# Memory key and value projections with the memory rows stationary and the weight columns moving

### What is the reference?

```python
def memory_kv(mem, g_mem, w_k, w_v):
    m = rmsnorm(mem, g_mem)                       # (1, 256, 2048)
    k = jnp.einsum('bmd,de->bme', m, w_k).reshape(B, N_MEM, XA_HEADS, XA_HD)   # 4 heads of 512
    v = jnp.einsum('bmd,de->bme', m, w_v).reshape(B, N_MEM, XA_HEADS, XA_HD)
    return k, v

def cross_attention(h, mem_k, mem_v, w_q, w_o):
    q = jnp.einsum('btd,de->bte', h, w_q).reshape(B, T, XA_HEADS, XA_HD)
    s = jnp.einsum('bthd,bmhd->bhtm', q, mem_k) * (XA_HD ** -0.5)
    p = jax.nn.softmax(s, axis=-1)
    o = jnp.einsum('bhtm,bmhd->bthd', p, mem_v).reshape(B, T, D_MODEL)
    return jnp.einsum('btd,de->bte', o, w_o)

mk, mv = memory_kv(mem_prompt, g_mem[l], xa_w_k[l], xa_w_v[l])      # both are also outputs
x_prompt += cross_attention(rmsnorm(x_prompt), mk, mv, ...)
x_sample += cross_attention(rmsnorm(x_sample), cache_mem_k[l], cache_mem_v[l], ...)
```

### Which lines change?

The roles in the memory projections are exchanged: a block of 128 memory rows is stationary, and 512 weight columns move. A unit is now four blocks of the contraction for 512 output columns; four units make a group, which fills two banks with 128 rows by 512 columns each. The result comes out as rows, so ScalarE scales it by the rows' norm as it copies it, and only the keys are transposed (from rows to channels). The weights of these two projections are loaded as 1024 rows by 512 columns for each slot instead of 2048 by 256. The norm of the memory rows is now taken from the rows themselves by ScalarE, ahead of `x_q`. For the samples' scores, the hi and lo halves of all sample queries are stacked and transposed once into half rows (`q_rows`, 32 partitions by 1024), and one matmul of 512 columns with a stationary column that picks two partitions spreads a head. A score pass follows the splits of a later unit, the store of the values goes out in four parts, and the loader takes both weight slots of a group first, then its four key tiles, then the store.

```diff
         self.down = k == DK_
+        self.wide = name in ("mem_k", "mem_v")
         self.loops = slots // 2
         self.narrow = self.down or name == "gu1"
         self.per = 2 if self.down else 4
-        self.cols = NM if name in ("mem_k", "mem_v") else TT
...
-        ident_r = place("ident_r", [P, P], R32, R1)
-        qc_hi = place("qc_hi", [P, KT], R32, R1 + 4 * P)
-        qc_lo = place("qc_lo", [P, KT], R32, R1 + 4 * P + 4 * KT)
+        pick_row = place("pick_row", [32, 2 * NB], R32, R1)
+
+        q_hi = place("q_hi", [P, 8, 2, 2, NB], R32, SSQ0)
+        q_both = place("q_both", [P, 8, 2, 2, NB], F32, SSQ0)
+        q_rows = place("q_rows", [32, 1024], R32, LEVELS0)
...
+        def wide(v):
+            return flat(v).rearrange("p (k c) -> p k c", c=512)
...
+            elif ph.wide:
+                w = xk if ph.name == "mem_k" else xv
+                parts = [(wide(raw[:, r, :, :])[:, 4 * m:4 * m + 4, :], kview(w, 8 * j + 4 * m, 4, i * 512, 512))
+                         for m in range(2)]
...
+        def rows_wait(eng, v, g):
+            eng.wait_ge(acc_free, PH["mem_v" if v else "mem_k"].t0 + 2 * g + 2 + ACC_CREDIT)
+
+        def wide_products(pe, ph, g, u):
+
+            b, n = (ph.u0 + u) % 2, ph.u0 + 4 * g + u
+            t = ph.t0 + 2 * g
+            if u == 0:
+                pe.wait_ge(acc_free, t + 2)
+            pe.wait_ge(lo_split, n + 1 + LO_CREDIT)
+            hi, lo = wide(w_hi[b][:, :, :]), wide(w_lo[b][:, :, :])
+            for k in range(4):
+                for c in range(2):
+                    tok = slice(c * P, (c + 1) * P)
+                    for m, (v, w) in enumerate(((ow_hi, lo), (ow_lo, hi), (ow_hi, hi))):
+                        mm = pe.matmul(ps[:, (t + c) % 4, :], v[:, 4 * u + k, tok], w[:, k, :],
+                                       start=u == 0 and k == 0 and m == 0, stop=u == 3 and k == 3 and m == 2)
+            mm.then_inc(units_done, 1)
...
             for name, b0 in (("mem_k", 0), ("mem_v", NB // 2)):
                 ph = PH[name]
-                for j in range(2):
-                    load(sp, ph, 0, j)
-                if b0 == 0:
-
-                    sp.wait_ge(units_done, ph.u0 + UNIT_CREDIT)
-                for h in range(XH):
-                    if b0:
-
-                        W(sp, "s_dot", XH * (b0 - 1) + h + 1 + 2)
-                    key_cache(b0, h)
-                if b0:
-                    W(sp, "kv_copied", KT + 2)
-                    store_rows("mem_k", XD * (XH - 1), XD).then_inc(N["k_out3"], 16)
-                    sp.dma_start(vc[0][:, :, :], a["cache_mem_v"][0][0].rearrange("(m p) h d -> p m (h d)", p=P))\
-                      .then_inc(vc_landed[0], 16)
-                with sp.Fori(1, ph.loops) as i:
+                for g in range(4):
                     for j in range(2):
-                        load(sp, ph, i, j)
-                        for h in (2 * j, 2 * j + 1):
-
-                            W(sp, "s_dot", i * XH + (XH * (b0 - 1) + h + 1 + 2))
-                            key_cache(i + b0, h)
-                    if b0 == 0:
-
-                        W(sp, "kv_copied", i * 4 + 2)
-                        store_rows("mem_k", i * XD - XD, XD).then_inc(N["k_out"], 16)
+                        load(sp, ph, g, j)
+                    if b0 + g == 0:
+
+                        sp.wait_ge(units_done, ph.u0 + UNIT_CREDIT)
+                    for h in range(XH):
+                        if b0 + g:
+
+                            W(sp, "s_dot", XH * (b0 + g - 1) + h + 1 + 2)
+                        key_cache(b0 + g, h)
+                    if b0 + g:
+                        rows_wait(sp, (b0 + g - 1) // 4, (b0 + g - 1) % 4)
+                        if b0 == 0 or g == 0:
+                            store_rows("mem_k", XD * ((b0 + g - 1) % 4), XD).then_inc(N["k_out"], 16)
+                        else:
+                            store_rows("mem_v", XD * (g - 1), XD).then_inc(kv_out, 16)
+                    if b0 and g == 0:
+                        sp.dma_start(vc[0][:, :, :], a["cache_mem_v"][0][0].rearrange("(m p) h d -> p m (h d)", p=P))\
+                          .then_inc(vc_landed[0], 16)
...
-                    W(sp, "kv_copied", 2 * KT + 2)
-                    store_rows("mem_v", 0, D).then_inc(kv_out, 16)
+                    rows_wait(sp, 1, 3)
+                    store_rows("mem_v", 3 * XD, XD).then_inc(kv_out, 16)
...
                     pe.wait_ge(m_taken, i * 4 + u + 1)
-                    pe.wait_ge(m_squared, i * 4 + u + 1)
                     pe.wait_ge(mt_ready, i * 4 + u + 1)
                     for c in range(2):
                         mm = turn(ps[:, W4 + u % 2, c * P:(c + 1) * P], mt[u % 2][:, c, :])
                     mm.then_inc(N["m_turned"], 1)
                     products(pe, ph, i, u, act_hi, act_lo)
             pe.wait_ge(m_taken, KT + 2)
-            sum_squares(3, NM)
-
-
-            for name, b0 in (("mem_k", 0), ("mem_v", NB // 2)):
-                ph = PH[name]
-                with pe.Fori(0, ph.loops) as i:
-                    for u in range(4):
-                        products(pe, ph, i, u, ow_hi, ow_lo)
-
-                        W(pe, "qc_split", i + b0 + 1)
-
-                        W(pe, "s_dot", i * 4 + (4 * b0 + u + 1))
-                        for d in range(4):
-                            for m, part in enumerate((qc_lo, qc_hi)):
-                                mm = pe.matmul(ps[:, 4 + u % 2, d * P:(d + 1) * P],
-                                               part[:, 4 * u + d:4 * u + d + 1].broadcast_to([P, P]), ident_r[:, :],
-                                               start=m == 0, stop=m == 1)
-                        mm.then_inc(N["s_qb"], 1)
-
-                        pe.wait_ge(acc_free, i * 4 + (ph.t0 + u + 1 + ACC_CREDIT))
-
-                        W(pe, "kv_copied", i * 4 + (4 * b0 + u + 1))
+
+            def spread_query(n):
+
+                W(pe, "s_dot", n + 1)
+                h = n % XH
+                mm = pe.matmul(ps[:, 4 + n % 2, :],
+                               pick_row[:, NB * (h // 2) + n // XH:NB * (h // 2) + n // XH + 1].broadcast_to([32, P]),
+                               q_rows[:, (h % 2) * XD:(h % 2 + 1) * XD], start=True, stop=True)
+                mm.then_inc(N["s_qb"], 1)
+
+            for n in range(2 * KT):
+                wide_products(pe, PH["mem_v" if n >= KT else "mem_k"], n // 4 % 4, n % 4)
+                if n == 0:
+                    pe.wait_ge(q_halved, 2)
+                    for k in range(8):
+                        mm = turn(ps[0:32, 6 + k // 4, (k % 4) * P:(k % 4 + 1) * P],
+                                  q_both[:, k, :, :, :].rearrange("p f m b -> p (f m b)"))
+                    mm.then_inc(q_turned, 1)
+                else:
+                    if n == 1:
+                        pe.wait_ge(q_kept, 1)
+                    spread_query(n - 1)
+                if n % 4 == 0 and 4 <= n <= KT:
+
+                    g = n // 4 - 1
+                    rows_wait(pe, 0, g)
+
+                    pe.wait_ge(k_kept, 2 * g + 2)
+                    for d in range(4):
                         for c in range(2):
-                            mm = turn(ps[:, 6 + u % 2, c * P:(c + 1) * P], vt[u % 2][:, c * P:(c + 1) * P])
-                        mm.then_inc(N["kv_turned"], 1)
+                            mm = turn(ps[:, 6 + d // 2, (d % 2) * NM + c * P:(d % 2) * NM + (c + 1) * P],
+                                      vm[:, c, g * XD + d * P:g * XD + (d + 1) * P])
+                    mm.then_inc(k_turned, 1)
+            spread_query(2 * KT - 1)
...
-            def memory_squares(i, u):
-
-                W(act, "m_turned", i * 4 + u + 1 + 2)
-
-                act.wait_ge(ssq_ready, i * 4 + (u + 2 * KT - 1))
...
+            act.wait_ge(mrows_landed, 16)
+            for c in range(NC):
+                act_link(act, act.activation(flat(kT[:, 0:8, :]), mrows[:, c, :], ACT.Square,
+                                             accum_out=small[:, MSUM, c:c + 1]))
             rms(2, TT, D)
-            run("x_q", none, "mem_k", memory_squares)
-
-            act.wait_ge(acc_free, PH["mem_k"].t0 + ACC_CREDIT)
-            rms(3, NM, D)
-            act.activation(ident_r[:, :], ident[:, :], ACT.Copy)
-
-            def sample_queries(b0):
-
-                def f(i, u):
-                    if u == 0:
-
-                        act.wait_ge(s_kept, i + b0 + 1)
-                        act.activation(qc_hi[:, :].unsqueeze(2), q[:, :, ds(i + (T + b0), 1)], ACT.Copy).then_inc(qc_ready, 1)
-                return f
-
-            def rows(b0):
-
-                def f(ph, i, u):
-                    W(act, "kv_turned", i * 4 + (4 * b0 + u + 1 + 2))
-                    if b0:
-
-                        W(act, "k_out", 16 * (XH - 1))
-                        if isinstance(i, int):
-                            W(act, "k_out3", 16)
```

(186 more changed lines are left out.)

### What does the profiler show before the change?

One profiled execution on the slowest core, in us unless ns is written; L12 is line 12 of the kernel. 1 busy time (PEld: TensorE's weight loads), 2 busy tenths in 40 slices (PEclk: granted clock), 3 DMA queues, 4 the chain that ended last, 5 costly groups with the idle time before them and its releaser, 6 DMA issues.

```text
span 2091.5 us, 37665 instructions
## 1 busy us (share of the span) xinstructions
PE 1950.5 (93%) x15153; PEld 1867.3 (89%) x15153; DVE 1171.4 (56%) x1608; ACT 767.2 (37%) x751; POOL 301.8 (14%) x266
## 2 busy tenths in 40 slices
PE   4999999769798798999999899999999999999996
PEld 3999999755797798999996598999999999999996
DVE  5788444553754665556556465555544455555443
ACT  1554553323222333333334233444433333333333
POOL 6000000000532354400000053000000000000231
PEclk9999999887997899999999999999999999999998
DMA  5556555502022654587876455767655676766452
GB/s 154 161 160 191 171 161 182 183 10 81 1 73 64 197 178 143 175 265 233 302 231 235 168 169 152 191 170 192 169 151 180 189 192 171 191 170 175 159 173 97
DMA packets 407580, 345.58 MB, mean 165 GB/s; under 512 B 10215, under 2 KB 393126, under 8 KB 404406
## 3 DMA queue, kind: packets, MB, share of 16 engines
q1 hardware_dynamic: 407526, 344.85, 54.3%
HBM read 328.90 MB, written 16.13 MB: 165 GB/s over the span
## 4 chain that ended last, share of the span: by engine, by line
PE 85%; DVE 7%; issue 2%; ACT 2%; POOL 1%; DMA 1%; DVEq 0%; POOLq 0%; ACTq 0%; SPq 0%
PE ps L384 71%; PE ps L791 2%; DVE w_lo L368 2%; PE ps L1110 1%; PE ps L916 1%; PE ps L1138 1%; PE ps L980 1%; PE ps L992 1%; PE ps L991 1%; PE ps L907 1%; PE ps L1065 1%; DMA vc<-in_cache_mem_v_dram 1%; PE ps L1022 1%; PE ps L1128 1%; DVE cacc L465 0%
## 5 line engine op out<-in xcount | busy, mean ns | idle before, releaser
L361 ACT ACTIVATE w_hi<-raw 128x2048 fp32r<-128x2048 f32 (+1 forms) x289 | 519.9, 1799 | 947.4 <-PE ps L384 932.8
L368 DVE TENSOR_TENSOR w_lo<-raw,w_hi 128x2048 fp32r<-128x2048 f32 (+1 forms) x289 | 628.3, 2175 | 265.9 <-ACT w_hi L361 262.2
L384 PE MATMUL ps<-act_hi,w_lo 128*128 128x264 f32 x2576 | 741.2, 288 | 3.9 <-DVE w_lo L368 1.9
L384 PE MATMUL ps<-act_lo,w_hi 128*128 128x264 f32 x2576 | 733.3, 285 | 0.0
L384 PE MATMUL ps<-act_hi,w_hi 128*128 128x264 f32 x2576 | 733.1, 285 | 0.0
L384 PEld LDWEIGHTS ps<-act_hi,w_lo 128*128 128x128 f32 x2576 | 488.6, 190 | 7.1 <-DVE w_lo L368 6.4
L384 PEld LDWEIGHTS ps<-act_lo,w_hi 128*128 128x128 f32 x2576 | 488.9, 190 | 0.7
L384 PEld LDWEIGHTS ps<-act_hi,w_hi 128*128 128x128 f32 x2576 | 486.1, 189 | 0.0
L384 PE MATMUL ps<-ow_hi,w_lo 128*128 128x264 f32 (+1 forms) x1024 | 293.7, 287 | 12.3 <-DVE w_lo L368 10.6
L384 PE MATMUL ps<-ow_lo,w_hi 128*128 128x264 f32 (+1 forms) x1024 | 289.6, 283 | 0.0
L384 PE MATMUL ps<-ow_hi,w_hi 128*128 128x264 f32 (+1 forms) x1024 | 289.5, 283 | 0.0
(11 more groups left out here) (366 smaller groups left out, 1837.8 us busy)
## 6 DMA issues: line engine op xcount, KB each, us to landing
raw<-in_w_in_dram SPq DMA_DIRECT2D x56, 1024.0 KB, 6.8
raw<-in_ffn_w_gate_dram SPq DMA_DIRECT2D x44, 1024.0 KB, 5.7
raw<-in_ffn_w_up_dram SPq DMA_DIRECT2D x44, 1024.0 KB, 9.0
raw<-in_ffn_w_down_dram SPq DMA_DIRECT2D x32, 768.0 KB, 4.8
raw<-in_ffn_w_down_dram SPq DMA_DIRECT2D x32, 640.0 KB, 6.1
raw<-in_w_out_dram SPq DMA_DIRECT2D x16, 1024.0 KB, 6.6
raw<-in_xa_w_q_dram SPq DMA_DIRECT2D x16, 1024.0 KB, 6.7
raw<-in_xa_w_k_dram SPq DMA_DIRECT2D x16, 1024.0 KB, 8.0
```

The lines of the kernel that those rows point to most:

```text
L361: act.activation(w_hi[b][:, 0:ph.k, :], raw[:, r, 0:ph.k, half * P:half * P + P], ACT.Copy)\
L368: dve.tensor_tensor(w_lo[b][:, 0:ph.k, :], raw[:, r, 0:ph.k, half * P:half * P + P], w_hi[b][:, 0:ph.k, :], ALU.subtract).then_inc(lo_spli ...
L384: mm = pe.matmul(ps[:, acc(ph, u), 0:ph.cols], w[b][:, k, :], v[:, kk + k, 0:ph.cols], start=first and k == 0 and m == 0, stop=last and k ...
```

### How long did it take before?

| quantity | value |
|---|---|
| time, median of 3 runs | 2089.89 us (2084.08 to 2095.74) |
| profiled execution: span | 2091.5 us |
| mean granted TensorE clock of the core | 0.963 |
| PE busy | 1950.5 us (93%) |
| DVE busy | 1171.4 us (56%) |
| ACT busy | 767.2 us (37%) |
| DMA, mean over the span | 165 GB/s |
| 900 to 1110 us (memory stage): clock, DMA share | 1.00, 0.79 and 0.75 |
| one instruction of a score pass (L1896, two in a pass), mean | 685 ns |
| value store of 2 MB, issue to landing | 13.2 us |
| waits for value tiles in the chain of the attention stage | 7.58 and 7.38 us |

### What was expected?

TensorE was taken to set the pace in the memory stage. The terms -35 + 20 + 5 - 4 gave -14 us, so 2076 us was predicted, range 2056 to 2096.

### What happened to the run time?

The edit cost 0.79% of the run time.

| | before | after |
|---|---|---|
| median | 2091.9 us (2084.1 to 2095.7) | 2108.5 us (2105.1 to 2109.8) |
| profiled execution: span | 2091.5 us | 2103.4 us |
| PE busy | 1950.5 us | 1938.0 us |
| clock, DMA share, GB/s, 900 to 1090 us | 1.00, 0.78, 255 | 0.96, 0.69, 242 |

The ratio is 1.0079, 95% interval 1.0062 to 1.0096: the change made the kernel 0.8% slower. Forecast were 2076 us and a range that ends at 2096. The two profiled executions lie 11.9 us apart and the medians 16.6, as the changed kernel's profile is of the fastest of its four executions.

A forecast was written before the change was run, and what follows sets the result against it.

The forecast's parts named there:

- TensorE's work in the memory stage: 32 memory-stage units, each 24 projection matmuls instead of 48 and one spread: from 217 to 182 us, -35 us.
- stalls for late weights, with slow units behind: Memory stage: 2 to 3 us of stall in six groups, 6 us more behind the value tile, about +20 us.
- end of the stage: Last score passes of the memory stage, now behind two splits: +5 us.
- attention stage: Three quarters of the value store leaves this stage, which may give 4 us there: -4 us.
- The strongest way to slower: Memory stage: matmul at twice 118 ns, gain 24 us, weights 7 us late in seven groups: +30, 2120 us; slower 0.11.

### Why was the prediction wrong?

The changed kernel took 2108.5 us against 2091.9 (ratio 1.0079, 1.0062 to 1.0096), where 2076 us was forecast. The main cause is that the new loading order asks for each group's weights too late: SyncE, which issues in order, stands behind a key tile that waits for a score pass, and TensorE stalls ahead of six of eight groups (a group is four units, a unit 24 matmuls and 512 output columns wide; a key tile is a piece of the samples' cached keys, and a score pass VectorE's work on one of them). With nothing but the next group's first weight slot moved ahead of that key tile and of the store, the same kernel took 2073.7 us, 0.95% faster than the kernel before (ratio 0.9905, 0.9885 to 0.9925).

The step that failed is the gain of TensorE's work in the memory stage (the projections of keys and values with the samples' scores between them): 35 us were forecast and 17.9 measured, which is less than the stalls take with the slow units behind them (24.4 us). The sum, as forecast and as the traces show it:

| term | forecast | measured |
|---|---|---|
| TensorE's work in the memory stage | -35 us | -17.9 us |
| stalls for late weights, with slow units behind | +20 us | +24.4 us |
| end of the stage | +5 us | +7.4 us |
| attention stage | -4 us | +3.4 us |
| sum | -14 us | +17.3 us |

The measured terms come from the profiled executions. TensorE's work is read from a kernel with both orders mended, the loader's as above and VectorE's with each score pass ahead of a later unit's split (the rounding of its weights into hi and lo parts): 201.5 us for 32 units against 219.4 in the kernel before. The stalls are what the changed kernel took more (225.9 us against 201.5). The end runs from the last product to the first transposes of the scores (9.9 us against 2.5), the attention stage from there to `x_o`, the output projection (77.5 us against 74.1). The query stage ahead gave back 0.9 us. That makes 16.4 us, where the medians differ by 16.6; the two profiled executions differ by 11.9, since the changed kernel's was 2.8 us shorter ahead of these stages and 1.7 behind them.

- **The work of TensorE (the step that failed most).** A projection matmul of 512 columns was put at 222 ns, half the price of an f32 matmul of as many columns, and a spread (the one matmul for each unit that copies a sample's query to all partitions) at 0.22 us. Measured were 232 ns and 0.63 us. The first: 32 x 24 x 10 ns is 7.7 us; twice the 118 ns that a matmul of 256 columns took in the kernel before, 236 ns, would have come nearer. The second: 32 x 0.41 us is 13 us. Some of this came back, as the stage before took 219.4 us and not the 217 of the forecast. Halving the number of matmuls brought next to nothing, since 48 of 256 columns took 5.68 us and 24 of 512 took 5.57 at their own pace: the time went by columns in both. The trap was the spread. Its price was computed from its 512 columns, but its own pace is only 0.23 us of it; with every spread issued twice a unit took 0.23 us longer. The other 0.4 us are gaps ahead of it and behind. The starts of the matmuls show them (changed kernel; start us, us, engine, line, what; L1123 is the spread): 0.32, 0.42 and 0.34 us from one to the next, where two matmuls of a unit are 0.23 apart:

```profile
906.94 0.39 PE L427 MATMUL ps<-w_hi,ow_hi 128*128 128x512 f32 x1
907.26 0.50 PE L1123 MATMUL ps<-q_rows,pick_row 32*128 32x512 f32 x1
907.68 0.50 PE L427 MATMUL ps<-w_lo,ow_hi 128*128 128x512 f32 x1
908.02 0.39 PE L427 MATMUL ps<-w_hi,ow_lo 128*128 128x512 f32 x1
```

The Trainium skill (TensorE: Matmul & The Clock Gate, section "LDWEIGHTS (loading the stationary operand)") says that a weight load costs by its columns, so that one of 32 rows takes as long as one of 128. The trace nearly agrees: 181 ns for the spread's load of 32 x 128, 192 to 193 for the projection's of 128 x 128. So the narrow shape saved 12 ns on the load. With the score passes moved ahead of the splits a spread still took 0.42 us of the chain. Whether the gaps come from the shape, or from the spread carrying a wait for a score pass at all, was not tried.

- **The stalls.** The mechanism was forecast and the size nearly: TensorE waited 19.6 us (1.9, 2.8, 2.4, 7.3, 2.5 and 2.7 us), where 20 were forecast. Left out was what follows a stall. Behind three of the six (1.9, 2.8 and 7.3 us long), TensorE ran part of the next unit at the lower level of its clock (granted 0.76 and 0.77 over two of these units), and the unit took 7.4 us instead of 5.8, 4.7 us in all. That the cause is the late request and neither the DMA engines' speed nor the splits is shown by the kernel with the one weight slot moved ahead: it moved 278 GB/s in a stretch where the changed one moved 242, and had no stall. Running the score pass ahead of a later unit's split, with the loader untouched, removed the same stalls but one (2080.9 us, ratio 0.9954, 0.9931 to 0.9978).

- **The end of the stage.** The last two score passes stand behind the splits for `x_o`, as forecast; from the last product to the first transposes of the scores it took 9.9 us where it had taken 2.5. Part of it is a seventh late load, which the forecast left out: ScalarE waited 9.8 us for the weights of `x_o`, and with that slot too asked for earlier the end took 7.1 us.

- **The attention stage.** It was to gain 4 us, as three quarters of the store of the values go out before it. It lost 3.4. Up to the second sample's values it took 24.3 us instead of 21.9: behind the idle end of the stage the first 16 score matmuls ran at a granted clock of 0.60 and took 5.65 us instead of 3.46. The waits for tiles of cached values stayed (7.64 and 8.41 us, against 7.58 and 7.38), so moving the store did not shorten them; what sets their length was not tried.

- **The strongest way to slower** named late weights of 7 us in each of seven groups and a gain of 24 us. It had the right cause, 236 ns for a matmul, which is near the measured 232, too high a price for the stalls, and still too much gain.

With both orders mended, what the TensorE change is worth remains: 17.9 us of the stage, of which the longer end and the attention stage take some 7 back (3.4 and 3.9 us in that kernel). The kernel with both orders mended took 2081.3 us against 2091.7 (ratio 0.9940, 0.9919 to 0.9961).

### What carries over to other kernels?

When one queue issues all transfers in order, write down for each wait in it when it ends and what stands behind it: a transfer whose buffer is free early must not stand behind one that waits for late work. Price a single odd matmul between two streams by its gaps, not by its columns; and price a stall of TensorE with the slower matmuls that may follow it.

### What did the runs show of the hardware?

A change of the clock level did not halve or double a 512-column matmul of the projections. In the unit behind a stall, its start-to-start time was 427 ns in the slow stretch and 232 ns after the clock rose:

```profile
943.21 0.63 PE L427 MATMUL ps<-w_hi,ow_hi 128*128 128x512 f32 x1
943.63 0.63 PE L427 MATMUL ps<-w_lo,ow_hi 128*128 128x512 f32 x1
944.06 0.63 PE L427 MATMUL ps<-w_hi,ow_lo 128*128 128x512 f32 x1
...
946.54 0.40 PE L427 MATMUL ps<-w_lo,ow_hi 128*128 128x512 f32 x1
946.77 0.39 PE L427 MATMUL ps<-w_hi,ow_lo 128*128 128x512 f32 x1
947.01 0.39 PE L427 MATMUL ps<-w_hi,ow_hi 128*128 128x512 f32 x1
```

427 ns is 512 columns at 1.2 GHz; at 2.4 GHz they would take 213 ns, and 19 ns more were measured, in each unit at the full clock that was read, in the changed kernel and in its variants. The Trainium skill (TensorE: Matmul & The Clock Gate, section "Wait — 56ns, not 53.3ns?") has the same 426.7 ns at the low clock and 215.7 ns at the high one. The trace agrees with the first and not with the second; here the measured 232 ns decides. What holds this kind of matmul back at the high clock was not tried.
